# Head pairs, a shorter key range and moved rotations in a two-block transformer kernel

**Profiler page.** How to read it: one execution, slowest core, us unless ns; L and a number is a source line. 1 busy time by engine, 2 the same in 40 slices (tenths; PEclk the granted TensorE clock), 3 DMA queues, 4 the chain that set the end, 5 groups by cost and what they waited for, 6 DMA issues and landing times.

```text
span 3136.4 us, 50161 instructions
## 1 busy us (share of the span) xinstructions
PE 2994.8 (95%) x20144; PEld 2671.1 (85%) x20144; DVE 1922.9 (61%) x2583; ACT 1200.9 (38%) x1313; POOL 59.3 (2%) x41
## 2 busy tenths in 40 slices
PE   8999999999989889999999998999999999999998
PEld 5786787887867689999989887998899898888996
DVE  5844566666657655465557867654555477776554
ACT  5211224221144354343343533544434344425444
POOL 0300000000000000010000000000100000000000
PEclk9999999999999989999999999999999999999999
DMA  7420233454522134455544323545454543234554
GB/s 281 171 85 27 108 141 130 166 172 150 181 74 80 54 134 176 170 195 177 201 172 176 108 96 134 186 177 192 176 186 177 213 161 135 95 128 156 186 187 148
DMA packets 72106, 475.16 MB, mean 151 GB/s; under 512 B 8016, under 2 KB 9200, under 8 KB 20112
## 3 DMA queue, kind: packets, MB, share of 16 engines
q1 hardware_dynamic: 58352, 418.47, 37.0%
q10 hardware_dynamic: 11520, 41.95, 4.0%
q0 software_dynamic: 2080, 12.57, 1.1%
HBM read 471.91 MB, written 1.05 MB: 151 GB/s over the span
## 4 chain that ended last, share of the span: by engine, by line
PE 85%; DVE 5%; issue 4%; ACT 2%; DVEq 2%; DMA 1%; POOLq 1%; POOL 0%; ACTq 0%; SPq 0%
PE ps L409 21%; PE ps L411 20%; PE ps L410 20%; PE ps L415 5%; PE ps L417 5%; PE ps L416 5%; PE ps L682 1%; DVE w_lo L1704 1%; PE ps L657 1%; PE ps L1065 1%; PE ps L1042 1%; POOLq L365 1%; PE ps L769 1%; POOL DM L366 0%; PE ps L788 0%
## 5 line engine op out<-in xcount | busy, mean ns | idle before, releaser
L1704 DVE TENSOR_TENSOR w_lo<-raw,w_hi 128x2048 fp32r<-128x2048 f32 x371 | 860.0, 2318 | 674.1 <-ACT w_hi L1229 671.5
L1229 ACT CAST w_hi<-raw 128x2048 fp32r<-128x2048 f32 x375 | 714.8, 1906 | 1274.0 <-PE ps L411 869.1
L409 PE MATMUL ps<-l_hi,w_hi 128*128 128x256 f32 x2896 | 835.8, 289 | 13.9 <-DVE l_lo L1838 5.8
L410 PE MATMUL ps<-l_lo,w_hi 128*128 128x256 f32 x2896 | 825.7, 285 | 0.0
L411 PE MATMUL ps<-l_hi,w_lo 128*128 128x256 f32 x2896 | 825.6, 285 | 0.0
L409 PEld LDWEIGHTS ps<-l_hi,w_hi 128*128 128x128 f32 x2896 | 562.4, 194 | 26.4 <-issue 20.7
L410 PEld LDWEIGHTS ps<-l_lo,w_hi 128*128 128x128 f32 x2896 | 562.5, 194 | 0.3
L411 PEld LDWEIGHTS ps<-l_hi,w_lo 128*128 128x128 f32 x2896 | 562.1, 194 | 0.0
L409 PE MATMUL ps<-h_hi,w_hi 128*128 128x512 f32 (+1 forms) x1088 | 388.6, 357 | 23.3 <-DVE h_lo L1765 15.9
L410 PE MATMUL ps<-h_lo,w_hi 128*128 128x512 f32 (+1 forms) x1088 | 383.4, 352 | 0.0
L411 PE MATMUL ps<-h_hi,w_lo 128*128 128x512 f32 (+1 forms) x1088 | 382.9, 352 | 0.0
(11 more groups left out here) (443 smaller groups left out, 4107.2 us busy)
## 6 DMA issues: line engine op xcount, KB each, us to landing
raw<-in_ws SPq DMA_DIRECT2D x396, 1024.0 KB, 4.8
aT<-in_aw ACTq DMA_DIRECT2D x80, 512.0 KB, 3.5
ln_rows<-in_lnrow POOLq DMA_DIRECT2D x4, 1024.0 KB, 7.2
X<-in_xt SPq DMA_DIRECT2D x1, 2048.0 KB, 16.0
dist<-in_ret_dist POOLq DMA_DIRECT2D x1, 2048.0 KB, 14.1
relB<-in_relb POOLq DMA_DIRECT2D x2, 1024.0 KB, 7.2
c_rows<-in_crow POOLq DMA_DIRECT2D x1, 1024.0 KB, 8.3
out<-X SPq DMA_DIRECT2D x1, 1024.0 KB, 4.8
```

Source lines behind the costliest of these rows:

```text
L409: mm(out_, w_hi[:, s % SPLIT, blk], rhs_hi, start=start, stop=False)
L410: mm(out_, w_hi[:, s % SPLIT, blk], rhs_lo, start=False, stop=False)
L1229: nc.scalar.copy(w_hi[:, s % SPLIT], raw[:, raw_slot(s)]).then_inc(hi_done, 1)
L1704: tt(w_lo[:, raw_slot(s)], raw[:, raw_slot(s)], w_hi[:, s % SPLIT].bitcast(F32), ALU.subtract).then_inc(lo_done, 1)
```

**Starting point.**

| | us |
|---|---|
| median of 3 runs | 3143.03 |
| lowest and highest | 3139.57, 3143.15 |
| the profiled execution | 3138.17 |
| its span (first to last instruction) | 3136.4 |
| TensorE busy | 2994.8 |
| VectorE busy | 1922.9 |
| ScalarE busy | 1200.9 |
| GpSimd busy | 59.3 |

**Computes.**

```python
ql, kl = rope_2d(ql), rope_2d(kl)                   # latent tokens only
att = einsum('bihd,bjhd->bhij', q, k) * decay       # decay = exp(|i-j| * log_gamma), 4 heads
o = einsum('bhij,bjhv->bihv', att, v)
```

```python
s = q @ k.T * D ** -0.5 - slope * abs(dist)          # band of CHUNK and the chunks before it
s = where(valid, s, -inf)
p = softmax(concatenate([s, sink]))[..., :-1]
o = p @ v
merged = gates[0] * (o_a @ w_br_a) + gates[1] * (o_b @ w_br_b) + gates[2] * (o_c @ w_br_c)
```

**Modification.**

**Retention.** The POOL instructions for `DM` go; `make_decays` does them on DVE, behind the copies of tiles 2, 4 and 6 and after tile 7, and only over the half of `expd` that isn't a plain factor. `RET_QKV_ADA` spreads the 16 conditioning products otherwise. The wait for all decays before the first value tile goes. The rotary products stand two behind each of the first four value tiles; the scores of head 0 stand behind the sixth value tile, their DVE part (`decays(0)`) behind the copy of the seventh. The steps j = 12 to 15 write to banks 4, 5, 6, 4, and their transposes to bank 7; the last two `head_turned` stand inside the first tile of `ret_g`, which waits for 12 copies only.

**Mixer.** Scores of the first 128 queries cover 128 keys, those of the second 256: 384 columns in place of 512. The 8 sink heads run as 4 pairs, one head on partitions 0 to 63 and one on 64 to 127, with scores in banks 4 and 5 and transposes in banks 6 and 7. So 8 iterations r take the place of 12; the products are laid out as `BESIDE_HEADS`. `scores(r)` of a pair waits for `soft_max(r-1)`. `gate_out` and `split_hi` stand in iterations 0, 2, 3, 4, 5, 6 on ACT, `split_lo` in 1, 2, 3, 4, 5, 6, 8 on DVE. The scaling of `CV` stands ahead of the loop. `vc` is written once in place of two arrangements.

```diff
-        RET_QKV_ADA = [0] + [2] * 8 + [0] * 7
+        RET_QKV_ADA = [0, 2, 1, 2, 1, 2, 1, 2, 1, 1, 1, 1, 1, 0, 0, 0]
-        HO_BANK = [0, 1, 3]
+        HO_BANK = [0, 1, 3] * 4 + [4, 5, 6, 4]
+        BESIDE_HEADS = [10] * 4 + [14] * 4 + [8] * 2
...
-            for h in range(RET_H):
-                pool.wait_ge(decays_exp, 2 * h + 2)
-                pool.wait_ge(dist_in, 16)
-                nc.gpsimd.tensor_tensor(expd[:], expd[:], dist[:, 2:4], ALU.mult)
-                pool.drain()
-                nc.gpsimd.tensor_tensor(DM[:, h], expd[:, 0], expd[:, 1], ALU.add).then_inc(decays_ready, 1)
...
+            def beside_value(u):
+
+                if u < 4:
+                    rotated(2 * u)
+                    rotated(2 * u + 1)
+                elif u == 5:
+                    ret_scores(0, 0)
+                    ret_scores(0, 1)
...
-            pe.wait_ge(ho_copied, 16)
-            wide("ret_g", 0, h_hi, h_lo, TT)
+            pe.wait_ge(ho_copied, 12)
+            wide("ret_g", 0, h_hi, h_lo, TT, early=lambda u: (head_turned(14), head_turned(15)) if u == 0 else None)
...
                 def scores(r):
                     if r >= 2:
-                        pe.wait_ge(b_max, layer * 12 + r - 1)
+                        pe.wait_ge(b_max, layer * 8 + (r - 1 if r < 4 else r))
+                    for cols, q0, keys in ((slice(0, P), 0, slice(0, P)), (slice(P, 3 * P), P, slice(0, T))):
+                        for a, h in heads_of(r):
+                            if r < 4:
+                                b, q, k = 4 + r % 2, qkb[:, h, q0:q0 + P], qkb[:, 4 + h, keys]
+                            else:
+                                rows = HALVES[a]
+                                b, q, k = 4 + a, qc[rows, h // 2, q0:q0 + P], kc[rows, 0 if h // 4 == a else 1, keys]
+                            ins = mm(ps[:, b, cols], q, k, start=True, stop=True)
                     ins.then_inc(b_s, 1)
...
                 scores(0)
-                for r in range(14):
-                    if r < 11:
+                for r in range(10):
+                    if r < 7:
                         scores(r + 1)
-                    products(4)
-                    if 1 <= r < 13:
+                    some = BESIDE_HEADS[r]
+                    products(some // 2)
+                    if 1 <= r < 9:
                         turn(r - 1)
-                    products(4)
+                    products(some - some // 2)
                     if r >= 2:
                         mix(r - 2)
...
+                gate_at = [0, 2, 3, 4, 5, 6]
+                for r in range(8):
...
-                    if r % 2 == 0:
-                        gate_out(r // 2, ACT.Identity)
-                        next_split(r // 2)
-                turned_copy(11)
+                    if r in gate_at:
+                        gate_out(gate_at.index(r), ACT.Identity)
+                        next_split(gate_at.index(r))
+                turned_copy(7)
...
+            def make_decays(h):
+
+                dve.wait_ge(dist_in, 16)
+                dve.wait_ge(decays_exp, 2 * h + 2)
+                tt(expd[:, :, 2:4], expd[:, :, 2:4], dist[:, 2:4, 2:4], ALU.mult)
+                dve.drain()
+                tt(DM[:, h], expd[:, 0], expd[:, 1], ALU.add).then_inc(decays_ready, 1)
...
-            dve.wait_ge(decays_ready, RET_H)
...
-                for r in range(15):
-                    if r < 12:
+                split_at = [1, 2, 3, 4, 5, 6, 8]
+                for r in range(11):
+                    if r < 8:
                         soft_max(r)
...
-                    if r % 2 and r < 14:
-                        next_split(r // 2)
+                    if r in split_at:
+                        next_split(split_at.index(r))
```

More of the change, by code:

```diff
@@ L1053, in turn @@
+                    for a, h in heads_of(r):
+                        b = 6 + r % 2 if r < 4 else 6 + a
+                        for n, own in enumerate((slice(0, P), slice(P, T), slice(T, 3 * P))):
+                            ins = nc.tensor.transpose(ps[:, b, n * P:n * P + P], TT2[:, r % 2, a, own], ident)
                     ins.then_inc(b_turned, 1)
                 def mix(r):
-                    pe.wait_ge(b_copied, layer * 12 + r + 1)
+                    pe.wait_ge(b_copied, layer * 8 + r + 1)
@@ L1057, in mix @@
                     if r >= 2:
[L1058 to L1065 removed]
+                        pe.wait_ge(b_taken, layer * 8 + r - 1)
@@ L1397, in _, with split_ada, body @@
             fn(small[:, 8:16], rr[:, 0:8], ACT.Ln).then_inc(lgam_ln, 1)
+            def split_ada(phase, plan):
+                def body(i, u, s, turn):
+                    split_hi(s + SPLIT, turn)
+                    next_aT(plan[u + 1])
+                return body
             def ret_decays(i, u, s, turn):
@@ L1442, in _ @@
             logs_and_exps()
-            def split_ada(phase, plan):
-                def body(i, u, s, turn):
-                    split_hi(s + SPLIT, turn)
-                    next_aT(plan[u + 1])
-                return body
             tiles("ret_out", 0, act, split_ada("ret_out", RET_OUT_ADA), 0, 6, per=16)
@@ L1992, in take_v @@
                      ).then_inc(sums_taken, 1)
-            each("ret_qkv", 0, take_qk, 0, 8, ada=RET_QKV_ADA)
+            each("ret_qkv", 0, take_qk_decays, 0, 8, ada=RET_QKV_ADA)
+            make_decays(3)
             def rotate(x, sums, cos, sin, tmp):
@@ L2018, in decays, with take_v_rotate @@
                     ALU.mult, ALU.mult).then_inc(att_decayed, 1)
-            decays(0)
+            def take_v_rotate(i, u):
+                take_v(i, u)
+                if u < 4:
+                    for r in (2 * u, 2 * u + 1):
+                        dve.wait_ge(rot_ready, r + 1)
+                        rotate(QK[:, 2 * r:2 * r + 2, LAT], ps[:, 4 + r % 4, :].rearrange("p (a b) -> p a b", b=T),
+                               rope_r[:, 0], rope_r[:, 1], rtmp).then_inc(rot_taken, 1)
+                        dve.drain()
+                elif u == 6:
+                    decays(0)
+            each("ret_qkv", 0, take_v_rotate, 8, 8, ada=RET_QKV_ADA[8:])
             for j in range(16):
@@ L2397, in soft_max @@
                         dve.drain()
-                        ts(sx[:, 2:4], sx[:, 0:2], -1.0, None, ALU.mult)
-                        dve.drain()
-                        ins = ts(sx[:, 8:10], sx[:, 2:4], sink, None, ALU.add)
+                        ts(low, top, -1.0, None, ALU.mult)
+                        ins = tt(far, sink, top, ALU.subtract)
                     ins.then_inc(b_max, 1)
                 def soft_prob(r):
-                    dve.wait_ge(b_exp, layer * 12 + r + 1)
-                    sx = softx[:, r % 2]
+                    dve.wait_ge(b_exp, layer * 8 + r + 1)
@@ L2410, in soft_prob @@
                     dve.drain()
-                    for qb in range(2):
-                        ins = ts(TT2[:, r % 2, qb], TT2[:, r % 2, qb], sx[:, 6 + qb:7 + qb], None, ALU.mult)
+                    for qb, own in ((0, slice(0, P)), (1, slice(P, 3 * P))):
+                        for a in range(1 if r < 4 else 2):
+                            n = 12 + 2 * qb + a
+                            t = TT2[:, r % 2, a, own]
+                            ins = ts(t, t, sx[:, n:n + 1], None, ALU.mult)
```

198 lines of the change are left out of this document (94 added, 104 removed).

**Outcome.** Change in run time: +0.7%.

The changed kernel takes 3161.86 us (median of 4 runs, 3160.0 to 3163.42); the kernel before, in the same comparison, 3142.95 (3139.57 to 3143.15). The ratio is 1.007, its 95% interval 1.0057 to 1.0082: 18.9 us slower. The profiled execution took 3161.2 us with a span of 3159.4, that is 23.0 over the 3136.4 of before.

A forecast was written before the change was run, and what follows sets the result against it. TensorE was taken to bound the kernel (85% of the span); -25 + 2 x (11.4 - 0.5 + 9.0) = +14.8 us on 3138.17, with half the 4.9 us median offset kept, gave 3156 us; 8-in-10 range 3134 to 3170.

The forecast's parts named there:

- Retention: Whole retention stretch up to the start of `ret_g`: waits and low clock removed, 24.9 us summed, 25 us faster taken.
- decays: Retention tiles: with GpSimd's multiply gone, waits for low parts (12.0 us), a low clock (1.9) and gap restarts (0.6) go.
- end of the phase: End of the retention's value tiles: waits of 2.5 and 1.9 us and a low clock go, 4.8 us net.
- transposes: End of the retention heads: last two sets move into a running tile, saving 3.9 us, plus 1.7 for low clock.
- CV's scaling: Ahead of the mixer's loop: moved into VectorE's wait for the swapped keys, it costs nothing.
- The ring at full clock: Mixer loop: waits through TensorE, ScalarE and VectorE close within one iteration; 83.2 us a layer against 71.8, 11.4 longer.
- The clock: Mixer loop: low clock behind five TensorE gaps a layer, 1.8 us each, 9.0 a layer; bounds nothing to 12.
- `vc`: Mixer: two extra writes that stood ahead of a TensorE wait go, 0.5 us less a layer.
- (1) The clock holds: Rival, mixer loop: ring as long as forecast but no low clock behind gaps; -3 us, 3140 us; chance 0.10.
- (2) The ring doesn't decide: Rival, mixer loop: TensorE's 13 us less a layer come through; -51 us, 3092; chance 0.14 with a partial form, about 3128.
- (3) Pairs not side by side: Rival, mixer: paired heads' scores and mixing don't overlap, 4.4 us a layer on top, 3165 us; chance 0.09.
- (4) No gain in the retention: Rival, retention: decays on VectorE delay a `split_lo`, so the gain doesn't come; 3180 us; chance 0.05.

The follow-up runs named there:

- the retention alone: The kernel before with only the retention half of the change, the mixer as before: 3119.67 us, ratio 0.9932.

**Why the prediction was right, and where its terms were off.**

The forecast was 3156 us and slower; 3161.86 was measured, inside the range and inside the forecast's own range of 3147 to 3165. The mechanism, a ring of waits that leaves TensorE five gaps a layer, is shown by three runs: other places for casts and splits take all gaps away, one moved cast takes one gap away, and filling the gaps gives back the clock's part. The sum was +14.8, the spans say +23.0. The 8.2 between them are these terms:

- **Retention, -25 forecast, -24.9 found at the start of `ret_g` and -24.6 at its end.** The start at 305.33 is where I put it, though my own sum without the low clock behind it gives 330.24 - 23.2 = 307.0. By parts, as forecast and as found at that start: decays 14.5 and 15.3, end of the phase 4.8 and 4.5, transposes 3.9 and 5.1. The 1.7 for the low clock behind the start isn't found as a gain. The clock there did rise, from 0.62 to 1.00, but the moved transposes, with a wait of 0.77 between them, now take 1.7 us inside `ret_g` (310.91 to 312.65), and at its end the gain is no larger than at its start. The transposes' move is then worth 4.5 us in all, as the run without it shows, for a forecast of 3.9 + 1.7. The swap product, 26.6 earlier in this profile, is 23.7 to 25.1 earlier in the other seven kernels with this retention. VectorE hides `make_decays` in each tile as the sum said; its split beside them takes what an undisturbed one does:

```profile
127.34 1.23 DVE L2008 TENSOR_TENSOR DM<-expd 128x1024 f32<-128x1024 f32 x1
128.48 2.28 DVE L1718 TENSOR_TENSOR w_lo<-raw,w_hi 128x2048 fp32r<-128x2048 f32 x1
```

- **CV's scaling, "costs nothing", 3.6 us found (two waits of 1.9; 1.8 each in the spans).** This step failed. I called VectorE's idle time ahead of the loop a wait for the swapped keys. It also waits there for ScalarE's `NR`, so the scaling starts late, and the copy of the keys, which TensorE waits for, stands behind it:

```profile
1714.44 1.23 DVE L2399 TENSOR_TENSOR CV<-CV,NR 128x1024 f32<-128x1024 f32 x1 [2.92 <-ACT NR L1248]
...
1716.94 0.42 DVE L2404 COPY kc<-ps 128x256 f32<-128x256 f32 x1
```

The prediction doesn't ask what stands behind the moved instructions and who waits for that. The run with the keys copied first showed the second half: turned round, they cost nearly as much elsewhere.

- **The ring at full clock, 83.2 a layer forecast, 84.1 found.** From the run with filled gaps: the maxima of head 3 at 19.7 us (19.6 forecast), rings of 11.4, 13.5, 13.0 (11.2, 12.0, 13.0; the 1.5 over in the second are the slowed clock there), then 15.5 until `turn(6)` (13.7 + 1.4) and a rest of 12.4 (12.3). The links were each read from a row, and each held.
- **The clock, 9.0 a layer forecast, 10.4 found.** 2.1 a gap against 1.8. The mean is inside the bounds of nothing and 2.4, but the first two gaps cost 2.6 each. The 1.8 came from two places of other work; why these cost more, no run shows.
- **`vc`, -0.5.** The wait behind it fell from 1.8 to 1.4 us in each layer; about right.

In sum: ahead of the first loop the profiles show 26.6 where the sum had 25.5 (25 and 0.5 for `vc`), -1.1, no more than the scatter; the swapped keys cost 3.6; the loops are 22.7 + 22.9 us longer where the sum had 2 x 20.4, +4.8; the rest is 0.9. That makes the 8.2. The forecast was only 6 us off and not 8 by luck: it kept about 3 us for the offset of a median from before's quick profiled execution, and the changed kernel's median lies 0.7 above its own.

**The rivals.** Rivals 1 and 2 were worked out from the median of 3143 and the forecast from some 2 us less, so beside it they would read 3138 and 3090. (1) The clock holds: refuted, 0.50 to 0.58 behind each gap. The prediction weighed one gap of 3.15 us for it. The same trace has gaps of 2.85 and 3.47 us with 0.50 behind each, which it doesn't name, and its own price of 1.8 stands behind one of 2.52. The kernel with filled gaps, where the clock mostly does hold, took 3142.63. (2) The ring doesn't decide: refuted as the kernel stands, but its sum is what the code gives once the ring is open. I had 3092 for it; the kernel with casts and splits apart took 3095.53, with 3.6 us for the swapped keys in it. TensorE's busy time in a loop is 57.9 us there and was 70.1 before: 12 of the forecast 13. (3) Pairs not side by side: refuted, a pair's scores take 0.85 us. What a change of tiling mode costs by itself no run shows. (4) No gain in the retention: refuted.

**What to carry to other kernels.**

Before a loop over several engines is shortened, write down its ring: which instruction of this iteration waits, through other engines, for another of the same iteration. Work taken from the busiest engine is worth nothing while such a ring is longer than it; moving a conversion and its second half one iteration apart was worth 66 us here with no work saved. And a gap costs its length and about 2 us of low clock behind it, so that filling one with matmuls that nobody reads is a quick test of how much of a loss is the clock's.

**What was unexpected of the hardware.**

- The granted clock can fall after TensorE has resumed: behind a rest of 2.26 us it fell 1.7 us into the following work, and was 0.54 over the 3.7 us shown above; behind rests of 1.41 and 2.12 us in the same loop the matmuls kept their pace of 0.12 us. So a gap's price isn't all paid at its end.
- Two heads of 64 rows each, one on either half of the array (384 columns a head), take 0.85 to 0.87 us for scores whichever order they are issued in, where one head alone before took 1.05 for 512 columns; mixing takes 0.81 in turns and 1.07 one after the other.
- Whether a rest of 2.3 us is followed by the low clock differs between kernels that are the same there: behind the rest ahead of the matmul that waits for `mrt` the clock was 0.57 before and with the retention alone, and 1.00 in the changed kernel (the windows shown with the two halves). Over 1410 us of such shared work the profiled kernels differ by up to 2.8 us, and the retention alone lost 6.7 us behind its first loop that no edit explains. I argue, and no run shows by itself, that the clock makes this scatter.
